# Value projection of the first layer, high part by high part, with earlier first operands and one result store per queue

**Trace summary.** One profiled execution on the slowest core, in us unless ns is written; L12 is line 12 of the kernel. 1 busy time (PEld: TensorE's weight loads), 2 busy tenths in 40 slices (PEclk: granted clock), 3 DMA queues, 4 the chain that ended last, 5 costly groups with the idle time before them and its releaser, 6 DMA issues.

```text
span 438.0 us, 7481 instructions; the slowest of 8 cores (435.6 to 438.0 us)
## 1 busy us (share of the span) xinstructions
PE 425.2 (97%) x2814; PEld 349.7 (80%) x2814; DVE 278.3 (64%) x481; ACT 229.9 (52%) x421; POOL 36.4 (8%) x43
## 2 busy tenths in 40 slices
PE   4999999999999999999999999999999999999995
PEld 2778877768789899999999999999889985333663
DVE  2987866777766388999999884675837552211101
ACT  4754557657574477667666665544736542310201
POOL 1310401011010000000222000101100110000000
PEclk9999999999999999999999999999999999999999
DMA  7967136110163769999999989985899999999991
GB/s 178 271 217 243 56 102 171 49 48 1 51 200 100 276 211 315 332 342 330 330 327 343 316 238 250 337 287 187 260 328 320 341 350 307 342 342 345 305 344 46
DMA packets 34324, 106.64 MB, mean 243 GB/s; under 512 B 4016, under 2 KB 6320, under 8 KB 34288
## 3 DMA queue, kind: packets, MB, share of 16 engines
q1 hardware_dynamic: 33248, 104.69, 74.6%
q10 hardware_dynamic: 1040, 1.46, 1.1%
HBM read 105.88 MB, written 0.26 MB: 242 GB/s over the span
## 4 chain that ended last, share of the span: by engine, by line
PE 91%; DMA 2%; DVE 2%; SPq 2%; ACT 2%; issue 1%; DVEq 0%
PE ps L594 15%; PE ps L600 14%; PE ps L783 8%; PE ps L907 7%; PE ps L754 6%; PE ps L580 4%; PE ps L581 4%; PE ps L582 4%; PE ps L874 4%; PE ps L688 3%; PE ps L669 2%; DMA x_all<-in_xT 2%; PE ps L862 2%; PE ps L928 2%; PE ps L653 1%; PE ps L847 1%
## 5 line engine op out<-in xcount | busy, mean ns | idle before, releaser
L1359 DVE TENSOR_TENSOR w_lo<-w_raw,w_hi 128x512 fp32r<-128x512 f32 (+2 forms) x34 | 30.9, 912 | 14.6 <-ACT w_hi L1046 14.4
L594 PE MATMUL ps<-xb,wf_hi 128*128 128x368 f32 x200 | 38.6, 335 | 0.0
L594 PE MATMUL ps<-xb,w_hi 128*128 128x368 f32 x192 | 37.0, 335 | 0.0
L1359 DVE TENSOR_TENSOR w_lo<-w_early,w_hi 128x1024 fp32r<-128x1024 f32 x24 | 29.3, 1223 | 8.9 <-ACT w_hi L1046 8.8
L594 PEld LDWEIGHTS ps<-xb,wf_hi 128*128 128x128 f32 x200 | 32.7, 189 | 0.3 <-ACT vC L1046 0.2
L594 PEld LDWEIGHTS ps<-xb,w_hi 128*128 128x128 f32 x192 | 31.4, 189 | 0.2 <-issue 0.2
L1359 DVE TENSOR_TENSOR wf_lo<-w_early,wf_hi 128x1024 fp32r<-128x1024 f32 x22 | 26.7, 1218 | 4.6 <-ACT wf_hi L1046 4.5
L1046 ACT ACTIVATE w_hi<-w_early 128x1024 fp32r<-128x1024 f32 x24 | 25.1, 1051 | 6.1 <-PE ps L600 4.7
L1046 ACT ACTIVATE w_hi<-w_raw 128x512 fp32r<-128x512 f32 (+2 forms) x34 | 24.5, 724 | 6.2 <-DMA w_raw<-in_w_vB 3.7
L600 PE MATMUL ps<-xb,wf_lo 128*128 128x184 f32 x200 | 25.7, 271 | 0.0
L600 PEld LDWEIGHTS ps<-xb,wf_lo 128*128 128x128 f32 x200 | 25.7, 191 | 0.0
(11 more groups left out here) (324 smaller groups left out, 1071.1 us busy)
## 6 DMA issues: line engine op xcount, KB each, us to landing
w_early<-in_w_u SPq DMA_DIRECT2D x37, 512.0 KB, 18.0
w_early<-in_w_d SPq DMA_DIRECT2D x23, 512.0 KB, 13.7
w_raw<-in_w_u SPq DMA_DIRECT2D x19, 512.0 KB, 12.5
w_early<-in_w_c SPq DMA_DIRECT2D x12, 512.0 KB, 7.5
w_raw<-in_w_d SPq DMA_DIRECT2D x11, 512.0 KB, 15.2
w_late<-in_w_u SPq DMA_DIRECT2D x9, 512.0 KB, 16.2
w_raw<-in_w_B SPq DMA_DIRECT2D x16, 256.0 KB, 3.1
w_raw<-in_w_eo SPq DMA_DIRECT2D x8, 512.0 KB, 5.2
```

Of the source, the lines that this page charges most:

```text
L594: mm(halves(dst[:, 0:2 * W], W), tile(c, j)[0], pair, start=(k == 0), stop=False, skip_group_check=True)
L1359: return tt(out, full, high.bitcast(F32), sub)
```

**Starting point.**

| | us |
|---|---|
| median of three runs | 441.83 |
| the profiled execution | 439.91 |
| its span, slowest core | 438.0 |
| spans of the 8 cores | 435.6 to 438.0 |
| TensorE busy | 425.2 (97%) |
| VectorE busy | 278.3 (64%) |
| ScalarE busy | 229.9 (52%) |
| DMA engines' share, main queue | 74.6% |

**Task.**

```python
def rmsnorm(x, g):
    xf = x.astype(jnp.float32)
    y = xf * lax.rsqrt(jnp.mean(xf * xf, axis=-1, keepdims=True) + EPS)
    return (y * g.astype(jnp.float32)).astype(x.dtype)
...
def even_mixer(h, w_in, ...):
    z = h @ w_in                      # h = rmsnorm(x, ev_norm): (1, 512, 1024)
    c_q, c_kv, k_pe, qkv_b = jnp.split(z, ...)
    ...                               # the values of B are 512 columns of qkv_b
...
return rmsnorm(h, final_norm)         # 64 own tokens x 1024 per core
```

**Change tried.**

- The leading five value chunks run in another order: for all four token tiles high x high, then high x low, then low x high, each with its own wait. Chunk 0 does so for token tiles 0 and 1, then for 2 and 3.
- The high part of the first half of input tile 0 is made by VectorE ahead of the first weight split, not by ScalarE. Input tile 1 is loaded and split whole.
- The load of the constants (identity and ones, 160 KB, on ScalarE's queue) moves from behind the first square to behind the second value chunk.
- The result leaves in one store per queue (128 rows of 256 columns), not in two of 64 rows.

```diff
@@ -234,7 +234,7 @@
 EO_ORDER[6] = EO_ORDER[6][:4]
 
 X_PARTS = [(k, k + 1) for k in range(8)]
-HALVED = 2
+HALVED = 1
 TILES_AT = {s: [s + 1] for s in range(4)}
 TILES_AT[4], TILES_AT[5] = [5, 6], [7]
 X_PART = [n for n, (a, b) in enumerate(X_PARTS) for _ in range(a, b)]
@@ -373,7 +373,7 @@
 
         landed = [sem(f"landed{i}") for i in range(RAW_PLACES)]
         x_landed = [sem(f"x_landed{i}") for i in range(len(X_PARTS))]
-        half_landed = [sem(f"half_landed{i}") for i in range(HALVED)]
+        half_landed, first_high = sem("half_landed"), sem("first_high")
         res_landed, gain_landed, cst_landed, pair_landed, tK_landed, tables_landed, bias_landed, \
             cmask_landed, fin_gain_landed, stored = [sem(n) for n in (
                 "res_landed gain_landed cst_landed pair_landed tK_landed tables_landed bias_landed "
@@ -550,7 +550,7 @@
                 if n < LEADING + 1:
                     load(n)
                 if n < HALVED:
-                    sp.dma_start(x_all[:, n, 0:S // 2], xT[:, n, 0:S // 2]).then_inc(half_landed[n], 16)
+                    sp.dma_start(x_all[:, n, 0:S // 2], xT[:, n, 0:S // 2]).then_inc(half_landed, 16)
                     sp.dma_start(x_all[:, n, S // 2:S], xT[:, n, S // 2:S]).then_inc(x_landed[n], 16)
                     continue
                 sp.dma_start(x_all[:, a:b, :], xT[:, a:b, :]).then_inc(x_landed[n], 16)
@@ -567,9 +567,8 @@
                 if c == 28:
                     sp.dma_start(x[:], xT[:, :, 0:W]).then_inc(res_landed, 16)
             sp.wait_ge(fin_dve, 1)
-            for hd in range(2):
-                sp.dma_start(out[:, hd * S + S // 2:(hd + 1) * S], rows[hd * NQ:(hd + 1) * NQ, S // 2:S]).then_inc(stored, 16)
-            sp.wait_ge(stored, 64)
+            sp.dma_start(halves(out, S).rearrange("n h c -> h n c")[:, :, S // 2:S], rows[:, S // 2:S]).then_inc(stored, 16)
+            sp.wait_ge(stored, 32)
 
         @block.tensor
         def _(pe):
@@ -803,7 +802,7 @@
             def use(phase, i):
 
                 c = CHUNK[phase, i]
-                if split_cols(c) and not (phase == "u0" and i >= TOGETHER or phase in ("d0", "c")):
+                if split_cols(c) and not (phase == "u0" and i >= TOGETHER or phase in ("d0", "c") or phase == "vB" and i < LEADING):
                     pe.wait_ge(w_lo_ready, SPLIT_NO[c] + 1)
                 if not split_cols(c) or phase == "A":
                     pe.wait_ge(landed[raw_place(c)[0]], LANDINGS[c])
@@ -822,9 +821,25 @@
                         k, m = 2 * i + j // 2, j % 2
                         last = mm(ps[:, 2, m * W:(m + 1) * W], raw_tile(c, j), xq[:, k, :], start=(k == 0 and m == 0),
                                   stop=(k == KT - 1), skip_group_check=True)
+                elif phase == "vB" and i < LEADING:
+                    hi, lo = parts(c)
+                    for ts in ((0, 1), (2, 3)) if i == 0 else (range(4),):
+                        pe.wait_ge(w_hi_ready, SPLIT_NO[c] + 1)
+                        if i == 0 and ts[0] == 0:
+                            pe.wait_ge(first_high, 1)
+                        else:
+                            pe.wait_ge(xn_hi_done, i + 1)
+                        for t in ts:
+                            mm(ps[:, 4 + t, :], xn_hi[:, i, t * P:(t + 1) * P], hi, start=(i == 0), stop=False)
+                        pe.wait_ge(w_lo_ready, SPLIT_NO[c] + 1)
+                        for t in ts:
+                            mm(ps[:, 4 + t, :], xn_hi[:, i, t * P:(t + 1) * P], lo, start=False, stop=False)
+                        pe.wait_ge(xn_lo_done, i + 2 if ts[-1] == 3 else 1)
+                        for t in ts:
+                            last = mm(ps[:, 4 + t, :], xn_lo[:, i, t * P:(t + 1) * P], hi, start=False, stop=False)
                 elif phase == "vB":
                     for t in range(4):
-                        pe.wait_ge(xn_lo_done, 2 * i + 1 + t // 2 if i < HALVED else i + 1 + HALVED)
+                        pe.wait_ge(xn_lo_done, i + 1 + HALVED)
                         last = product(ps[:, 4 + t, :], xn(i, t * P, (t + 1) * P), parts(c), i == 0, i == KT - 1)
                 elif phase == "vA":
                     pe.wait_ge(tab_done, 2)
@@ -1184,14 +1199,14 @@
             def input_high(k):
 
                 g = GAIN["ev"] + k
-                for a, b in ((0, S // 2), (S // 2, S)) if k < HALVED else ((0, S),):
-                    act.wait_ge(half_landed[k] if b < S else x_landed[k], 16)
-                    copy(xn_hi[:, k, a:b], x_all[:, k, a:b], gain[:, g:g + 1]).then_inc(xn_hi_done, 1)
+                a = S // 2 if k < HALVED else 0
+                act.wait_ge(x_landed[k], 16)
+                copy(xn_hi[:, k, a:S], x_all[:, k, a:S], gain[:, g:g + 1]).then_inc(xn_hi_done, 1)
 
             input_high(0)
             split(1)
+            act.wait_ge(half_landed, 16)
             nc.scalar.activation(sq[:, 0, :], x_all[:, 0, :], ACT.Square).then_inc(sq_act, 1)
-            act.dma_start(cst[:, 0:2 * P + NQ], consts).then_inc(cst_landed, 16)
             for s in range(NS):
                 for k in TILES_AT.get(s, ()):
                     input_high(k)
@@ -1242,6 +1257,8 @@
                         residual(name, j)
                 for k in TILES_AT.get(s, ()):
                     nc.scalar.activation(sq[:, k, :], x_all[:, k, :], ACT.Square).then_inc(sq_act, 1)
+                if past(s) == ("vB", 1):
+                    act.dma_start(cst[:, 0:2 * P + NQ], consts).then_inc(cst_landed, 16)
                 if past(s) == ("ckv", 0):
                     root(rms[:], 3, S, "ev", DM)
                 if past(s) == ("kpe", 0):
@@ -1346,8 +1363,7 @@
             act.wait_ge(y_gained, 1)
             copy(rows[:, 0:S // 2], rows[:, 0:S // 2], row_scale).then_inc(fin_act, 1)
             act.wait_ge(fin_act, 1)
-            for hd in range(2):
-                act.dma_start(out[:, hd * S:hd * S + S // 2], rows[hd * NQ:(hd + 1) * NQ, 0:S // 2]).then_inc(stored, 16)
+            act.dma_start(halves(out, S).rearrange("n h c -> h n c")[:, :, 0:S // 2], rows[:, 0:S // 2]).then_inc(stored, 16)
 
         @block.vector
         def _(dve):
@@ -1567,13 +1583,16 @@
                 nc.vector.tensor_copy(o[HD:P, g, :], ps[HD:P, OB, OFF1:PTW]).then_inc(o_dve, 1)
 
             dve.wait_ge(gain_landed, 16)
+            dve.wait_ge(half_landed, 16)
+            nc.vector.tensor_scalar_mul(xn_hi[:, 0, 0:S // 2], x_all[:, 0, 0:S // 2], gain[:, GAIN["ev"]:GAIN["ev"] + 1]
+                                        ).then_inc(first_high, 1)
             split(0)
 
             def input_low(k):
 
                 g = GAIN["ev"] + k
                 for a, b in ((0, S // 2), (S // 2, S)) if k < HALVED else ((0, S),):
-                    dve.wait_ge(xn_hi_done, k + 1 + HALVED if k >= HALVED else 2 * k + (1 if b < S else 2))
+                    dve.wait_ge(*((xn_hi_done, k + 1) if b == S else (first_high, 1)))
                     stt(out=xn_lo[:, k, a:b], in0=x_all[:, k, a:b], scalar=gain[:, g:g + 1], in1=xn_hi[:, k, a:b].bitcast(F32),
                         op0=mul, op1=sub).then_inc(xn_lo_done, 1)
 
@@ -1785,8 +1804,7 @@
             for j in range(4):
                 g = GAIN["ev"] + 2 * j
                 if 2 * j < HALVED:
-                    pool.wait_ge(half_landed[0], 16)
-                    pool.wait_ge(half_landed[1], 16)
+                    pool.wait_ge(half_landed, 16)
                 pool.wait_ge(x_landed[X_PART[2 * j]], 16)
                 pool.wait_ge(x_landed[X_PART[2 * j + 1]], 16)
                 tt(xq[:, 2 * j:2 * j + 2, :], x_all[:, 2 * j:2 * j + 2, 0:W],
```

**Estimate beforehand.** VectorE, packed from 18.46 us and waiting on an input tile, was taken to bound the start, and the store issues the end. 0.3 + 0.5 = 0.8 us off 441.83 gave 441.0 us, range 439.7 to 442.2.

**After the run.** The edit cost 1.4% of the run time.

The changed kernel takes 448.38 us (median of 4 runs) against 442.5 us for the kernel before on the same chip (median of 4), so it is about 6 us slower. Without the one long execution of each (486.88 and 507.41 us) the ratio is 1.0136, with a 95% interval of 1.0118 to 1.0153. The prediction said 441.0, between 439.7 and 442.2.

What follows compares the result with a forecast made beforehand.

Steps and rivals of the forecast that it cites:

- 0.5 us saved: At the kernel's end, one store per queue drops half of ScalarE's 1.31 us of issues: 0.5 us if the larger issue costs more.
- TensorE starts about 1.2 us sooner: At the start, chunk 0 needs only the first half's high part, ready near 4.7 us; first matmul was at 6.03.
- the 0.2 to 0.5 forecast: Chunk 1 on TensorE starts 0.2 to 0.5 us sooner: no low part awaited, no constants loading beside its input tile.
- Only 0.3 us of this survives: At the squares sum, VectorE sets the start; earlier landing of the tile ScalarE copies at 17.70 gives 0.3 us (0 to 0.6).
- The way to the slower side: Constants delay last input tiles and squares sum 0.6 us, TensorE half clock before chunk 1, store slow as two: 442.6 us.

**Why the prediction was wrong.**

The changed kernel took 448.38 us against 442.5, and 441.0 had been predicted. The main cause of the loss is the single store per queue, whose landing had been counted as unchanged. Its access pattern on the result's side has the two column halves as the slowest dimension, so each store runs on 2 of the 16 DMA engines, and both queues share the same slow rate of 48 GB/s. Put on the kernel before alone, with nothing else of the change, this store cost 4.8 us (466.9 against 462.06 us, all with some cores at a lower clock) and 4.9 us in the median span of the cores at full clock (442.3 against 437.4), and the end came 8.5 us behind the store's issue instead of 3.3 us. With a single store per queue whose slowest dimension is 16, the whole change took 439.35 us beside 440.13 for the kernel before, in one run each.

- **The store, "0.5 us saved": wrong in its sign.** The prediction said that one store per queue with the same bytes drops half of ScalarE's issue time from the end. It counted issues and bytes and took the landing as unchanged; it never asked how the new pattern is divided among the DMA engines. The stretch from the store's issue to the end grew by 5.2 to 5.4 us. The issue did not shrink on ScalarE of the slowest core either, 1.29 us against 1.31. Where it did shrink by half, to 0.63 us with a slowest dimension of 16, that stretch was 3.1 us in the mean of eight cores against 3.4 before, so even then only about 0.2 us of the 0.5 was there. By the Trainium skill, "DMA: Bandwidth & Descriptors", section "Rules for kernel authors", an outermost dimension below 16 confines a DMA to at most that many engines; the 4 small packets at the end, where 64 stood before, agree.
- **TensorE starts about 1.2 us sooner: right in mechanism, too large in size.** It was 0.96 us on the slowest cores (5.07 against 6.03 us) and 0.87 in the mean of eight. The prediction had the first operand ready near 4.7 us; on the slowest core VectorE began it at 4.57 and needed 0.35 us. The second chunk started 0.47 us sooner, inside the 0.2 to 0.5 forecast.
- **Only 0.3 us of this survives, since the sum of the squares waits for VectorE: about right in size, wrong for most cores in its reason.** The matmul that sums the squares moved by 0.4 us (mean of eight cores, 25.1 to 24.7 us). But a wait for VectorE just ahead of it shows on only two of the eight cores before and three after. TensorE lost the rest of its head start by its own work: the same matmuls up to that point kept it busy for 19.3 us instead of 18.8, as more of the first ones ran at the slow rate (two in 0.85 us where it is 0.47 later). The other profiles agree: over the cores at full clock, that busy time is 18.8 us with the old start (12 cores) and 19.2 with the new one (34 cores). That the size came out near is in part luck. With the two stores per queue put back and the rest of the change kept, the kernel took 461.2 us against 462.06, and 440.24 us beside 440.49 and 442.2 in the runs with all cores at full clock; that the front gains more than 0.3 us is not resolved by these runs.
- **The way to the slower side was a different one.** The prediction named late input tiles, half clock in the gap ahead of the second chunk and a store as slow as two, 442.6 us in all. On the slowest core input tile 4 was taken up 0.7 us sooner and the matmuls behind the gap ran at full rate; the slow rate that did cost time was that of the very first matmuls. The store alone went far past the 442.6.
- **What stays open.** The store's 4.8 us and a front that gains some 0.8 us leave about 2 us of the measured 6. In the profiled execution, three of the eight cores, the slowest among them, needed 2.7 to 2.9 us more than the kernel before between the sum of the squares and the store, and TensorE waited there 1.8 to 2.4 us for the last down projection's weights. Other kernels with the same code up to the store had such waits of 0 to 0.7 us on the other chips, and the old start with the single store had one of 0.6 us on one core, so the new start is not needed for such a wait. Whether the chip or the shifted load queue makes the longer ones was not settled; they are not the main cause.

**What to carry to other kernels.**

Before two DMAs are merged into one with a rearranged pattern, look at the slowest dimension of both sides: with the same bytes, 16 and 64 kept the end within 3.1 to 3.3 us of the issue, 8 gave 3.8 to 4.0 and 2 gave 8.5 to 8.8. Half tiles are better cut so that each queue stores whole rows of its half of the partitions (64 rows of 512 columns per queue kept the end at 3.2 us) than gathered under a leading dimension of 2. At the end of a kernel nothing hides a store, so its whole landing time is on the path. In every kernel here the count of small packets behind the stores was the number of stores times the engines that the pattern allows (4, 16, 32 and 64), so it tells at once how many DMA engines carried them.

An engine that starts sooner has gained only what its next necessary step shows. Here TensorE started 0.87 us sooner and was 0.4 us ahead 20 us later, without having waited longer: compare its busy time in the two stretches as well as its waits.

**What was not expected of the hardware.**

- The issue of a single store on fewer than 16 engines is hardly cheaper on ScalarE than two issues, which take 1.2 to 1.3 us: 1.0 to 1.3 us on 2 engines and 1.1 to 1.4 us on 8, but 0.63 us on 16.
- The two queues did not take different DMA engines: with 2 engines per store, both stores together kept the share at one tenth to two tenths, and together moved at most 48 GB/s.
- TensorE's first matmuls run at half their later rate, for six to all twelve matmuls of the first chunk and on some cores beyond it, while the granted clock of the same stretches reads 1.00. The matmul's own spacing (0.43 against 0.23 us) shows it, the clock column does not.
- TensorE's mean granted clock was 0.998 to 1.000 on the eight cores before and is 0.991 to 0.994 after, which looked like a cause and is a consequence. The view by stretches of core 4 shows the clock at the full level while TensorE works and at the lower one (1.2 GHz, 0.50) once it has only the store to outlast; the columns are the stretch and its length, busy time of PE, PEld, DVE, ACT and POOL, granted clock, DMA share and GB/s:

```profile
425.00:430.00 5.00, 4.38 (x40) 2.38 (x36) 0.00 (x0) 0.00 (x0) 0.00 (x0) 1.00 0.99 355
430.00:435.00 5.00, 3.77 (x30) 1.90 (x30) 0.43 (x1) 0.51 (x3) 0.00 (x0) 1.00 0.09 34
435.00:440.00 5.00, 0.61 (x4) 0.44 (x4) 0.94 (x3) 1.21 (x4) 0.00 (x0) 0.86 0.05 12
440.00:446.00 6.00, 0.00 (x0) 0.00 (x0) 0.00 (x0) 0.00 (x0) 0.00 (x0) 0.50 0.11 33
```
